# Delta rule with one joint product for new values and outputs, groups of a pair staggered, and a last layer on 258 tokens

### What does this kernel compute?

```python
# first block, D = 1024, 256 tokens: delta rule on 8 heads of 128, in 4 chunks of 64 tokens
u = sol[..., :dv];  w = sol[..., dv:]
qk = where(causal, einsum("bnhid,bnhjd->bnhij", q, k) * decay, 0.0)
def step(state, inp):
    q_n, k_n, u_n, w_n, qk_n, g_n = inp
    v_new = u_n - einsum("bhck,bhkv->bhcv", w_n, state)
    o_n = (einsum("bhck,bhkv->bhcv", q_n * exp(g_n)[..., None], state)
           + einsum("bhij,bhjv->bhiv", qk_n, v_new))
    g_last = g_n[..., -1]
    k_dec = k_n * exp(g_last[..., None] - g_n)[..., None]
    state = state * exp(g_last)[..., None, None] + einsum("bhck,bhcv->bhkv", k_dec, v_new)
    return state, o_n
# then, over the head dimension
o = o * rsqrt(mean(square(o), axis=-1, keepdims=True) + RMS_EPS)
o = o * norm_w * silu(z)
# second block: 16 meta tokens ahead of the 256; D_FF_2 = 2816; two layers of
    h = h + concatenate([o_gla, o_fox], axis=-1) @ w_out[i]
    h = h + conv_ffn(rms_norm(h, ffn_norm[i]), w_up[i], conv_w[i], conv_b[i], w_down[i])
return rms_norm(h, final_norm)[:, N_META:]
# conv_ffn: causal depthwise convolution of width 3 over tokens, between w_up and w_down
```

### Which lines change?

The values and the outputs' state term of a chunk come out of one product of 128 output rows: a block of 64 columns of negated w and 64 columns of scaled queries stands side by side as the stationary operand. Two matmuls of `dg_kw` for the first chunk are left out. Outputs now lie with tokens on partitions, in two banks; the sum of squares is a reduction on VectorE in place of a matmul with ones, the scaling is on VectorE, and four transposes bring the result back. The gate with silu(z) moves from GpSimd into VectorE's gain. Group 1 (and 3) begins only when its neighbour has come to the second level of its inverse. In the last layer of the second block, the product with `w_out`, the up-projection and the convolution act on the last 258 tokens and the down-projection on the last 256.

```diff
+LEAD = META - 2
+LAST2 = LEN2 - LEAD
...
+def tokens_of(f):
+
+    return SEQ if f == 0 else LAST2 if f == LAYERS else LEN2
...
-            o.weights(down, 8 * g * P, (8 * g + GROUP_TILES[g]) * P, 0, D, u_operand(("uf", f, g)), T, evac_down(g), f"down{f}{g}")
-
+            o.weights(down, 8 * g * P, (8 * g + GROUP_TILES[g]) * P, 0, D, u_operand(("uf", f, g)), SEQ if f == LAYERS else T, evac_down(g),
+                      f"down{f}{g}", first=T - SEQ if f == LAYERS else 0)
...
+        lead = LEAD if f == LAYERS else 0
...
-            o.weights(up, 0, D, (gate_at + k0 + g0) * P, (gate_at + k1) * P, operand, T, evac_gate_tile(g, g0), f"up{f}{g}")
-            o.weights(up, 0, D, (value_at + k0) * P, (value_at + k1) * P, operand, T, evac_value_tile(g), f"value{f}{g}")
+                o.weights(up, 0, D, gate_at * P, (gate_at + g0) * P, raw_operand(v), T, rescaled(v, evac_gate_tile(0, 0)), f"raw{f}", first=lead)
+            o.weights(up, 0, D, (gate_at + k0 + g0) * P, (gate_at + k1) * P, operand, T, evac_gate_tile(g, g0), f"up{f}{g}", first=lead)
+            o.weights(up, 0, D, (value_at + k0) * P, (value_at + k1) * P, operand, T, evac_value_tile(g), f"value{f}{g}", first=lead)
...
-        o.weights(("w_out_2", l), 0, D, 0, D, u_operand(("o2", l)), LEN2, evac_out(l), f"w_out{l}")
-        ffn(l + 1, ("w_up_2", l), ("w_down_2", l), x_operand(("ffn", l)), LEN2, KF, 0)
+        o.weights(("w_out_2", l), 0, D, 0, D, u_operand(("o2", l)), tokens_of(l + 1), evac_out(l), f"w_out{l}", first=LEAD * (l + 1 == LAYERS))
+        ffn(l + 1, ("w_up_2", l), ("w_down_2", l), x_operand(("ffn", l)), tokens_of(l + 1), KF, 0)
...
+        if g % 2:
+            yield from need(("dg_xx", g - 1, 2))
...
-        yield from grab(("dg_u", g), 3)
+        yield from grab(("dg_u", g), 2)
...
+        put("dg_qq", g)
         r = yield from do("dg_minus_w", g)
         give(("dg_kw", g), "dg_minus_w", 2 * r - 1)
         give(("dg_kw_odd", g), "dg_minus_w", 2 * r)
...
-        yield from grab(("dg_o", g), 2)
+        yield from grab(("dg_oa", g), 2)
         for n in range(SEQ // CH):
+            if n == 3:
+                yield from grab(("dg_ob", g))
             if n:
-                yield from grab(("dg_v", g, n))
+                yield from need(("dg_qq", g))
                 yield from do("dg_v", g, n)
-                put("dg_oq", g, n)
-                r = yield from do("dg_vn", g, n)
-                give(("dg_v", g, n), "dg_vn", r)
+                yield from do("dg_vn", g, n)
             if n < 3:
...
         yield from do("dg_o_square", g)
-        yield from grab(("dg_o_norm", g))
-        yield from do("dg_o_norm", g)
-        r = yield from do("dg_o_rsqrt", g)
-        give(("dg_o_norm", g), "dg_o_rsqrt", 2 * r - 1)
+        yield from do("dg_o_sum", g)
+        yield from do("dg_o_rsqrt", g)
+        r = yield from do("dg_o_scale", g)
+        give(("dg_oa", g), "dg_o_scaled", 4 * r - 2)
+        give(("dg_ob", g), "dg_o_scaled", 4 * r)
+        yield from grab(("dg_ot", g))
+        yield from do("dg_ot", g)
+        yield from need(("z_silu", 2 * g), ("z_silu", 2 * g + 1))
         r = yield from do("dg_o_gain", g)
-        give(("dg_o", g), "dg_o_gain", r)
-        yield from do("dg_o_gate", g)
...
+        def chunk_out(g, n):
+            b = bank("dg_oa" if n in (1, 2) else "dg_ob", g)
+            return b[:, 0:2 * P] if n % 2 else b[:, 2 * P:4 * P]
+
+
+        def w_and_queries(g, n, part_):
+            x = arena[:, DBUF + 3072 * (g % 2) + 1536:DBUF + 3072 * (g % 2) + 2304].rearrange("p (h n c) -> p h n c", h=2, n=3)
+            side = n % 2 if part_ == "w" else 1 - n % 2
+            return x[:, :, n - 1:n + 2:2, side * CH:(side + 1) * CH] if n == 1 else x[:, :, n - 1, side * CH:(side + 1) * CH]
+
+        def w_q_block(g, hh, n):
+            a = DBUF + 3072 * (g % 2) + 1536 + (3 * hh + n - 1) * P
+            return arena[:, a:a + P]
...
-                    h, l = xh[:, k, 0:T], xl[:, k, 0:T]
+                    h, l = (x[:, k, un["first"]:un["first"] + T] for x in (xh, xl))
...
-                        t = mm(banks_of[r][:, i * CH:(i + 1) * CH], KW(g)[half(r), i, :], XT(g)[half(r), i, :])
+                        if (i % 2, r) != (0, 0):
+                            t = mm(banks_of[r][:, i * CH:(i + 1) * CH], KW(g)[half(r), i, :], XT(g)[half(r), i, :])
...
             def dg_v(g, n):
-                b = enter("dg_v", g, n)
+                if n != 2:
+                    enter("dg_oa" if n == 1 else "dg_ob", g)
+                b = chunk_out(g, n)
                 pe.wait_ge("dg_minus_w", 2 * at("dg_minus_w", g))
+                pe.wait_ge("dg_qe", 2 * at("dg_qq", g))
                 pe.wait_ge("dg_state", 2 * at("dg_state", g, n - 1))
                 for hh in range(2):
-                    t = mm(b[half(n), hh * P:(hh + 1) * P], MINUS_W(g)[:, 4 * hh + n, :], STATE(g)[:, hh, :])
+                    t = mm(b[:, hh * P:(hh + 1) * P], w_q_block(g, hh, n), STATE(g)[:, hh, :], n != 2 and hh == 0, True, True)
                 t.then_inc(S["dg_v"], 1)
-
-            def dg_oq(g, n):
-                b = enter("dg_o", g)
-                pe.wait_ge("dg_state", 2 * at("dg_state", g, n - 1))
-                pe.wait_ge("dg_qe", 2 * at("dg_qe", g) - 1)
-                for hh in range(2):
-                    mm(b[:, hh * SEQ + n * CH:hh * SEQ + (n + 1) * CH], STATE(g)[:, hh, :], qkv_chunk(g, 0, hh, n), n == 1 and hh == 0, False)
...
-            def dg_o(g, r):
-                b = enter("dg_o", g)
-                pe.wait_ge("dg_vn", at("dg_vn", g, r + 2))
+            def dg_o(g, a):
+                pe.wait_ge("dg_vn", at("dg_vn", g, a + 2))
                 pe.wait_ge("dg_qkt", at("dg_qkt", g))
                 for hh in range(2):
-                    for n in (r, r + 2):
+                    for n in ((1, 2), (0, 3))[a]:
                         i = 2 * hh + n // 2
-                        t = mm(b[:, hh * SEQ + n * CH:hh * SEQ + (n + 1) * CH], VNEW(g)[half(r), i, :], QKT(g)[half(r), i, :], False, (r, hh, n) == (1, 1, 3))
+                        t = mm(chunk_out(g, n)[half(n + 1), hh * P:(hh + 1) * P], QKT(g)[half(n), i, :], VNEW(g)[half(n), i, :], False, True, True)
                 t.then_inc(S["dg_o"], 1)
 
-            def dg_o_norm(g):
-                b = enter("dg_o_norm", g)
-                pe.wait_ge("dg_o_square", at("dg_o_square", g))
-                mm(b[:, :], C("ones"), O_SUM(g)).then_inc(S["dg_o_norm"], 1)
+            def dg_ot(g):
+                b = enter("dg_ot", g)
+                pe.wait_ge("dg_o_scaled", 4 * at("dg_o_scale", g))
+                turned(b, lambda i: O_UNIT(g)[:, i, :]).then_inc(S["dg_ot"], 1)
...
-                    dst = MINUS_W(g).rearrange("p (i r) n -> p r i n", r=2)[:, r]
-                    e.mul(dst, blocks(bank(name, g)[:, 0:4 * CH]), -1.0).then_inc(S["dg_minus_w"], 1)
+                    src = bank(name, g)[:, 0:4 * CH].rearrange("p (h a c) -> p h a c", h=2, a=2)
+                    e.mul(w_and_queries(g, 2 - r, "w"), src if r else src[:, :, 1], -1.0).then_inc(S["dg_minus_w"], 1)
...
             def dg_o_square(g):
-                act.wait_ge("dg_o", at("dg_o", g, 1))
-                fn(O_SUM(g), by_head(bank("dg_o", g)[:, :]), ACT.Square).then_inc(S["dg_o_square"], 1)
+                for a in range(2):
+                    act.wait_ge("dg_o", at("dg_o", g, a))
+                    for n in ((1, 2), (0, 3))[a]:
+                        rows, p = half(n + 1), n // 2
+                        fn(O_SQ(g)[rows, p:p + 3:2, :], by_tile(chunk_out(g, n))[rows], ACT.Square).then_inc(S["dg_o_square"], 1)
 
             def dg_o_rsqrt(g):
-                x = O_SUM(g)
-                act.wait_ge("dg_o_norm", at("dg_o_norm", g))
-                fn(x, by_head(bank("dg_o_norm", g)[:, :]), ACT.Ln, bias=EPS["rms"], scale=1.0 / A_DK).then_inc(S["dg_o_rsqrt"], 1)
+                x = O_STAT(g)
+                act.wait_ge("dg_o_sum", at("dg_o_sum", g))
+                fn(x, x, ACT.Ln, bias=EPS["rms"], scale=1.0 / A_DK).then_inc(S["dg_o_rsqrt"], 1)
                 act.wait_ge("dg_o_rsqrt", 2 * at("dg_o_rsqrt", g) - 1)
                 fn(x, x, ACT.Exp, scale=-0.5).then_inc(S["dg_o_rsqrt"], 1)
...
+            def dg_qq(g):
+                dve.wait_ge("dg_qe", 2 * at("dg_qe", g) - 1)
+                dve.wait_ge("dg_kw", at("dg_kw", g))
+                q = qkv(g, 0).rearrange("p h (n c) -> p h n c", c=CH)
+                e.tensor_copy(w_and_queries(g, 1, "q"), q[:, :, 1:4:2, :]).then_inc(S["dg_qq"], 1)
+                e.tensor_copy(w_and_queries(g, 2, "q"), q[:, :, 2, :]).then_inc(S["dg_qq"], 1)
...
-                tt(x, x, by_tile(bank("dg_v", g, n)[half(n), 0:2 * P]), ALU.add).then_inc(S["dg_vn"], 1)
+                tt(x, x, by_tile(chunk_out(g, n))[half(n)], ALU.add).then_inc(S["dg_vn"], 1)
...
+            def dg_o_sum(g):
+                dve.wait_ge("dg_o_square", 4 * at("dg_o_square", g))
```

(57 more changed lines are left out.)

17 lines of the change are left out of this document (9 added, 8 removed).

### Where does the old version spend its time?

How to read it: one execution, slowest core, us unless ns; L and a number is a source line. 1 busy time by engine, 2 the same in 40 slices (tenths; PEclk the granted TensorE clock), 3 DMA queues, 4 the chain that set the end, 5 groups by cost and what they waited for, 6 DMA issues and landing times.

```text
span 1383.0 us, 27722 instructions
## 1 busy us (share of the span) xinstructions
PE 1331.8 (96%) x11328; PEld 1272.7 (92%) x11328; DVE 914.7 (66%) x1504; ACT 782.1 (57%) x1448; POOL 505.1 (37%) x525
## 2 busy tenths in 40 slices
PE   6899999999999899999989999999999999999997
PEld 6898888898999799999877989999999898999997
DVE  6886673855456787767684458667588435866664
ACT  2554663644564555645677567545478655754643
POOL 0699997983022041302125032203133303130303
PEclk9899999999999999999999999999999999999999
DMA  9766543432565356565423345555554244555551
GB/s 385 251 228 228 184 155 99 155 130 92 165 184 180 111 157 206 186 182 149 140 70 107 126 132 171 180 171 180 151 171 152 79 134 125 168 174 178 172 156 54
DMA packets 63501, 221.91 MB, mean 160 GB/s; under 512 B 7904, under 2 KB 10000, under 8 KB 62352
## 3 DMA queue, kind: packets, MB, share of 16 engines
q1 hardware_dynamic: 63376, 220.15, 50.4%
HBM read 219.06 MB, written 1.05 MB: 159 GB/s over the span
## 4 chain that ended last, share of the span: by engine, by line
PE 84%; POOL 7%; DVE 5%; DMA 1%; SPq 1%; ACT 1%; issue 1%; DVEq 0%; POOLq 0%; ACTq 0%
PE bank L1414 82%; POOL w_ada_late L2723 3%; PE bank L1417 2%; POOL arena L2725 2%; DVE weights_lo L2193 2%; DVE arena L2201 1%; SPq L1362 1%; POOL arena L2766 1%; DMA arena<-in_w_early 1%; DMA w_ada_late<-in_w_late 0%; DVE residual L2201 0%; POOL arena L2721 0%; ACT arena L1781 0%; DVE residual L2193 0%; DVE small L2635 0%
## 5 line engine op out<-in xcount | busy, mean ns | idle before, releaser
L2193 DVE TENSOR_TENSOR weights_lo<-raw_weights,weights_hi 128x1024 fp32r<-128x1024 f32 (+1 forms) x367 | 455.0, 1243 | 246.4 <-ACT weights_hi L1787 245.6
L1787 ACT CAST weights_hi<-raw_weights 128x1024 fp32r<-128x1024 f32 (+1 forms) x367 | 378.6, 1033 | 383.4 <-PE bank L1414 373.5
L1414 PE MATMUL bank<-hin_hi,weights_hi 128*128 128x256 f32 (+2 forms) x1576 | 469.1, 298 | 9.7 <-POOL hin_lo L2690 4.3
L1414 PE MATMUL bank<-hin_hi,weights_lo 128*128 128x256 f32 (+2 forms) x1576 | 452.3, 287 | 0.0
L1414 PE MATMUL bank<-hin_lo,weights_hi 128*128 128x256 f32 (+2 forms) x1576 | 451.3, 286 | 0.0
L1414 PE MATMUL bank<-u_hi,weights_hi 128*128 128x272 f32 (+2 forms) x1312 | 381.5, 291 | 9.4 <-POOL u_lo L2690 6.2
L1414 PE MATMUL bank<-u_hi,weights_lo 128*128 128x272 f32 (+2 forms) x1312 | 376.0, 287 | 0.0
L1414 PE MATMUL bank<-u_lo,weights_hi 128*128 128x272 f32 (+2 forms) x1312 | 375.2, 286 | 0.0
L1414 PEld LDWEIGHTS bank<-hin_hi,weights_hi 128*128 128x128 f32 x1576 | 301.1, 191 | 20.6 <-issue 11.4
L1414 PEld LDWEIGHTS bank<-hin_lo,weights_hi 128*128 128x128 f32 x1576 | 300.9, 191 | 1.6 <-issue 1.0
L1414 PEld LDWEIGHTS bank<-hin_hi,weights_lo 128*128 128x128 f32 x1576 | 301.0, 191 | 0.0
(11 more groups left out here) (145 smaller groups left out, 1075.1 us busy)
## 6 DMA issues: line engine op xcount, KB each, us to landing
raw_weights<-in_weights SPq DMA_DIRECT2D x343, 512.0 KB, 3.7
w_ada_late<-in_w_late SPq DMA_DIRECT2D x32, 512.0 KB, 3.9
raw_weights<-in_weights SPq DMA_DIRECT2D x24, 384.0 KB, 3.0
arena<-in_w_early SPq DMA_DIRECT2D x8, 1024.0 KB, 11.6
arena<-in_bias SPq DMA_DIRECT2D x8, 256.0 KB, 2.9
residual<-in_x SPq DMA_DIRECT2D x1, 1024.0 KB, 13.9
out_x<-residual SPq DMA_DIRECT2D x8, 128.0 KB, 2.0
constants<-in_consts SPq DMA_DIRECT2D x1, 952.0 KB, 15.6
```

What stands on the lines that cost most here:

```text
L1414: return e.matmul(dst, left, right, start=start, stop=stop)
L1787: e.copy(unit_hi(i), unit_raw(i)).then_inc(S["split_hi"], 1)
L2193: return e.tensor_tensor(dst, a, b, op)
```

### How fast was the old version?

| | before |
|---|---|
| median of 3 runs | 1385.84 us |
| profiled execution, its own time | 1384.84 us |
| its span | 1383.0 us |
| TensorE busy | 1331.8 us (96%) |
| TensorE weight load busy | 1272.7 us (92%) |
| VectorE busy | 914.7 us (66%) |
| ScalarE busy | 782.1 us (57%) |
| GpSimd busy | 505.1 us (37%) |
| TensorE in the chain that ended last | 84% |
| mean granted clock | 0.986 |

### What was predicted before the run?

The prediction took TensorE to bound the kernel at both places of the change. The last layer's 11.0 us and the delta rule's about 1 us led to 1374 us, 8 times in 10 between 1367 and 1380.

### Did it help?

Change in run time: -1.2%.

The changed kernel takes 1368.42 us in the median (1367.21 to 1372.01, 4 runs) against 1385.18 us before, measured beside it (1383.35 to 1386.92, 4 runs). The ratio is 0.9883, 95% interval 0.986 to 0.9907. That is 16.8 us between the medians, 13 to 19 us by the interval. Forecast were 1374 us and a range of 1367 to 1380, so the time lies inside the range. The profiled execution took 1367.99 us with a span of 1366.2 us; that of before had 1383.0 us.

A forecast was written before the change was run, and what follows sets the result against it.

The forecast's parts named there:

- The delta rule's own range: Whole delta part put at -1 us, between -6 and +6.
- The last layer: Shorter operands in w_out, up- and down-projection save 11.0 us together, at 0.42 ns a column.
- w_out: Last layer: its 192 matmuls each lose 14 columns; together with the up-projection's 1056 this gives 7.4 us.
- The start of the operand: Last layer: the operand starting at column 14 might be read more slowly, leaving half of the layer's 11 us.
- The delta rule: Products removed, less transposes and wider matmuls within a chunk: net gain about 1 us.
- Query products: Delta rule: 6 products of 128x64 for the outputs go per group, 24 of the 48 shown, worth 3.4 us.
- Value products: Delta rule: the prediction gave no separate saving or cost for them.
- The term within the chunk: Delta rule: matmuls within a chunk go from 64 to 128 columns and may take back 1 to 2 us.
- The norm: Delta rule: 4 norm matmuls of 512 columns go, worth 2.1 us, against 16 transposes for 2.7 us.
- the order of the groups: Delta rule: TensorE's thin stretch, 132 matmuls in 20 us, shows waits to be won or lost by the order.
- The feared other side: Recurrence stretches until projections run out, costing 8 us, and the layer gives half of its 11 us: 1388 us; slower 0.02.
- VectorE's longer tail: Delta rule: three more VectorE stages per group; with the stagger they stretch the recurrence, costing 8 us in the strongest counter-case.

### Why was the prediction right, and what was mis-sized in it?

**The main cause.** TensorE was at its limit both in the delta rule and in the last layer, and the change takes work from it in both: the delta rule ends 8.0 us sooner, since the products of its recurrence occupy TensorE's array half as often, and the last layer takes 8.6 us less by shorter operands. In the delta rule the queries now go through the half of the array that the value products left idle, and the products within a chunk go in pairs through two quarters of it. In place of 96 and 64 records one behind the other there are 48 records and 32 pairs, and inside a run each takes 110 to 112 ns. With the shorter layer alone the kernel took 1376.7 us against 1386.13 us, and its delta rule ended at 386.9 us as before (386.4), where the whole change ends it at 378.4 us. With each value product issued twice in the kernel before, the stretch of the delta rule grew by 5.4 us of work, and the records that were added take 5.2 us: nothing is hidden there. (That stretch is the time between the same two weight products, one ahead of the delta rule and one behind most of it, 243.0 us before and 234.7 us after. Work is what is left of it without TensorE's waits and without the time lost in spells of 3.4 us at half clock, each of which costs 1.7 us.) The kernel took 1393.48 us against 1386.13 us, 4.4 to 8.9 us more by the interval.

**The direction and the range were right.** The forecast said that the layer's saving in columns would show in full, which it did, and it put 1374 us in a range of 1367 to 1380; 1368.42 us was measured. The sum of 12 us was made of one term that was too large by 2.4 us and one that was too small by 7 us. That the total came within 6 us owes something to luck, for the two misses have opposite signs. The delta rule's own range, from 6 us gained to 6 us lost, did not hold its 8.0 us.

**The last layer: forecast 11.0 us, measured 8.6 us.** The forecast took 6.8 ns for 16 columns from two stretches of the kernel before and scaled by columns. It divided a stretch by all matmuls that touch it, two or so too many, and this shortens 118.7 ns to 118.2 and 125.3 to 125.0. Start to start, the up products went from 125.1 to 120.0 ns at 258 columns (5.1 ns, not 5.9) and the down products from 126.0 to 119.9 ns at 256 (6.1 ns, not 6.8). Over 1056 and 528 matmuls that is 1.2 us less, and some 0.3 us more went into longer spacings beside them. The other miss is w_out: its 192 matmuls were to give 1.1 us and gave 0.3. They too got shorter by 5.2 ns each, 1.0 us in all, but TensorE's two waits in that stage grew from 1.9 to 2.5 us. Before (us in total, times, longest):

```profile
PE bank L1414 <- POOL u_lo L2690: 1.2, 1, 1.2
PE bank L1414 <- POOL arena L2712: 0.7, 1, 0.7
```

After:

```profile
PE bank L1445 <- POOL u_lo L2743: 1.3, 1, 1.3
PE bank L1445 <- POOL arena L2765: 1.2, 1, 1.2
```

The second wait ends a chain of the other engines, 13 us long and without a matmul, so fewer columns don't shorten it. It goes back from GpSimd over ScalarE to VectorE, which makes the weights' low part. Here is a piece of it in the kernel after (start, length, what), and the kernel before has the same pieces:

```profile
1155.61 0.41 DVE hin_lo L2232
1156.03 0.34 DVE residual L2224
1156.36 0.95 DVE weights_lo L2224
1157.31 0.10 issue
1157.42 1.80 DVE weights_lo L2224
```

The start of the operand is not the cause. With all products of the layer reading from column 0 on, the stretch of up and down products took 191.67 us, against 191.72 us from columns 14 and 2. The down products lost 1.6 ns each by starting at column 2, and the up products gained 0.7 ns each by starting at column 14.

**The delta rule: forecast 1 us, measured 8.0 us.** This is the step that failed, and it failed in three prices. The total of the work saved is 9.6 us; TensorE waited 1.2 us more, and the stretch began 0.3 us later. Beside the three terms, which give 10.5 us, the other kinds of products took 0.9 us more.

- Query products. The forecast counted 24 of the 48 rows of shape 128 by 64 as going and priced them at 3.4 us. All 48 records went, for each of these f32 products leaves two records and the 24 products were all of them. From start to start they took 6.1 us.
- Value products. The forecast took the joint product to cost what the value product did, and so left that term at zero. The value products, 64 stationary columns in one half of the array, took 6.5 us, and the joint ones, 128 stationary columns, took 5.6 us. Values and queries together went from 12.6 to 5.6 us: 7.0 us saved, where 3.4 were forecast.
- The term within the chunk. The forecast added 1 to 2 us for 128 moving columns in place of 64. But the stationary operand went from 128 columns to 64 at the same time, and the products now alternate between quarters of the array. Before, its records were spaced 112 ns; after, two of them start 7 ns apart and a pair takes 110 ns. Its 64 records went from 7.2 to 3.7 us: 3.5 us saved. The two matmuls of `dg_kw` that fell away in each group gave nothing: a group's run of them takes 1.03 us with 12 records, and took 1.04 us with 16.

The norm was about right: it was forecast to cost 0.6 us. 8 records of 512 columns went and 16 transposes came, 1.0 us less as read, but 1.3 us of that is a half-clock stretch that had hit the 512-column records before. At full clock the two cancel: 1.6 us less and 1.6 us more.

The forecast also read waits out of a stretch of 20 us in which only 132 matmuls ran, and so left room for the order of the groups. There were none: TensorE was busy in all of these 20 us. The matmuls were few since a run of 512-column ones stood there, spaced up to 853 ns at half clock, and since value and query records of 109 to 112 ns stood there too.

**Why one whole-array product is so cheap.** The 48 joint records, with 128 moving columns, are spaced 112 ns in the median, and the 48 query records, with 64 moving columns, were spaced 112 ns too. So at this size the moving columns don't set the price. The Trainium skill's page "TensorE: Matmul & The Clock Gate", section "LDWEIGHTS (loading the stationary operand)", gives the load of the stationary operand by its columns alone, which makes an estimate of 107 ns for 128 columns and 53 ns for 64. The spacing of 112 ns in this trace is near the first. The loads' own rows last longer, 192 and 137 ns in the median, but differ by 55 ns, near the 53 ns of that rule. No run here changes the load alone, so that the load sets the 112 ns is not shown. It can't be all, for records of 64 stationary columns that stayed in one half of the array were spaced 109 ns.

When the joint product was issued as two products in the two halves in turn, the second started 7 ns behind the first, and a pair took 110 ns. The Trainium skill's page "TensorEngine Tiling (Array Packing)", section "Key Properties", says that different tiles can load weights and multiply in parallel; the pair's 110 ns, against 109 ns for one record alone, agree with it. With the joint product split like that the kernel took 1372.74 us. Its stretch of the delta rule has 2.9 us more of work than with the product whole, 1.3 us of them in the records themselves. So of the 7.0 us that values and queries gave, 5.7 stay saved when they go through the two halves in turn, and only 1.3 us come from their being one product.

These 1.3 us lie at the ends of runs of equal records. In the kernel before, the first record of a run of values is spaced 160 ns and the last 203 ns, with 109 to 110 ns between. In the kernel with the joint product split the first pair takes 160 ns and the last one 210 ns. The joint records show 107 to 113 ns from the first on (once 193), and 31 to 205 ns at the last.

**The stagger gives nothing.** Without it the changed kernel took 1367.07 us, against 1368.42 us with it, and the delta rule ended 1.5 us sooner, half-clock time taken out. The forecast had allowed up to 6 us either way for the order; TensorE waited for nothing that the trace shows between 180 and 380 us before, and in the kernel after only twice, as its waits in that stretch show (us in total, times, longest):

```profile
PE bank L1445 <- DVE arena L2224: 0.9, 1, 0.9
PE bank L1445 <- DVE small L2398: 0.3, 1, 0.3
```

Without the stagger 0.2 us of waits are left between 180 and 380 us.

**The feared other side did not come.** VectorE's longer tail was to stretch the recurrence. VectorE was busy 9 us more over the kernel, and 14.5 and 14.0 us of 20 in the two stretches of the delta rule looked at, and cost TensorE the 1.2 us of waits above at most.

**What stays open.** The chunk term was not changed alone; that its 3.5 us come from its new form rests on the spacing inside its own runs, 112 ns a record before and 110 ns a pair after. The wait of 0.9 us, at 202 us in the kernel after, is probably the stagger's: the kernel with the joint product split, which has the stagger too, has one of 0.5 us at 203 us, and the kernel without it has none there. Where the other 1.6 us of the split product's 2.9 us go is not settled; 0.9 us of them are longer spacings of the weight products in the stretch.

### What carries over to other kernels?

Where TensorE is the bound, price a small product by the spacing of its starts and by the part of the array that it fills, not by its moving columns: two products of 64 stationary columns in the same half cost twice what they cost side by side, and a whole-array product of 64 moving columns costs what one of 128 does. Short runs of one shape cost extra at both ends: 160 and 203 ns there, where 109 ns is the spacing inside. Before multiplying, check how many records of the trace one product leaves. Compare two executions at the nth matmul of a fixed kind, and take out the half-clock stretches first, for the 1.7 us that one of 3.4 us costs are as large as many of the effects sought. Take out TensorE's waits too.

### What did the runs show that was not expected?

- Spacing of matmuls with 128 stationary columns at full clock: 112 ns at 64 and at 128 moving columns in f32. In the weight products that read the operand `u_hi` or `u_lo` it is 118.9 ns at 256 columns (start 0, first block), 120.7 ns at 258 (start 0), 123.0 ns at 264 (start 8) and 125.1 ns at 272 (start 0). Two columns over 256 cost 1.9 ns, the next six 2.3 and the next eight 2.2: columns near 256 are not of one price.
- The start of the moving operand changes the spacing by 0.5 to 1.6 ns, in either direction: from 118.3 to 119.9 ns at 256 columns (start 0 to 2), 118.8 ns there at start 8, and from 120.7 to 120.0 ns at 258 (start 0 to 14).
- Stretches at half clock lie at other times in other executions: in the delta rule at 234 us before and at 159 us after, and at 453 us only after. Each shifts what stands behind it by 1.7 us where TensorE is busy. Ahead of the delta rule it need not. With the joint product split, 10.2 us were lost to half clock there in place of 8.5, but TensorE's waits in the same time were 6.0 in place of 9.6 us, and the delta rule's stretch began 2.3 us sooner.
